# Turning a prompt tile's normalised output behind the next tile's value product

### What is the reference?

```python
s = jnp.einsum('bqhcd,bkhcd->bchqk', qf, kf) * (HEAD_DIM ** -0.5)   # two halves c of 64
s = jnp.where(mask, s + bias, -jnp.inf)
p = jax.nn.softmax(s, axis=-1)
w = p[:, 0] - lam * p[:, 1]
o = jnp.einsum('bhqk,bkhe->bqhe', w, v.astype(jnp.float32))
o = o * lax.rsqrt(jnp.mean(o * o, axis=-1, keepdims=True) + SUBLN_EPS)
o = o * subln_g.astype(jnp.float32) * (1.0 - lam_init)
```

### What was edited?

In the list of steps of the differential kind, `turn_out` of the tile before stood between the turning of a tile's weights (`turns`) and the mixing of the next tile's softmax (`soft` 2). It now stands behind the tile's value product (`product`). The second kind's list is as before.

```diff
--- before.py
+++ after.py
@@ -721,13 +721,14 @@
             out += soft(*one, 1) if one else []
             out += scores(*two) if two else []
             out += turns(it, i)
-            out += [(("turn_out", *tiles[n - 1]), 3)] if n else []
         else:
             out += turns(it, i)
             out += soft(*one, 1) if one else []
             out += scores(*two) if two else []
         out += soft(*one, 2) if one else []
         out += product(it, i)
+        if kind == DIFF and n:
+            out.append((("turn_out", *tiles[n - 1]), 3))
         if i == 1 and it:
             out.append((("store", it - 1), 0))
     if kind == DIFF:
```

### What did one profiled run look like?

One profiled execution on the slowest core, in us unless ns is written; L12 is line 12 of the kernel. 1 busy time (PEld: TensorE's weight loads), 2 busy tenths in 40 slices (PEclk: granted clock), 3 DMA queues, 4 the chain that ended last, 5 costly groups with the idle time before them and its releaser, 6 DMA issues. The chain is left out here.

```text
span 1551.4 us, 26106 instructions
## 1 busy us (share of the span) xinstructions
PE 1337.9 (86%) x8895; PEld 967.1 (62%) x8895; DVE 791.4 (51%) x1042; ACT 661.9 (43%) x1078; POOL 143.2 (9%) x175
## 2 busy tenths in 40 slices
PE   7999999997898889768989898699829999999940
PEld 6878888885665556455656564488616666667620
DVE  3321122103646555546777768644356666666637
ACT  5410221013555555635555565423225565556512
POOL 1000000000000000100000000000011222222025
PEclk9999999998999979988999999799959999999985
DMA  5622432267687858656878794354257997632277
GB/s 200 202 84 73 130 115 85 84 212 228 207 274 252 293 193 301 199 170 207 268 245 306 245 305 160 95 172 162 98 228 282 387 413 280 226 121 109 82 283 252
DMA packets 159645, 319.14 MB, mean 206 GB/s; under 512 B 21816, under 2 KB 50907, under 8 KB 155419
## 3 DMA queue, kind: packets, MB, share of 16 engines
q1 hardware_dynamic: 146666, 274.48, 51.8%
q0 software_dynamic: 7200, 26.22, 4.9%
q10 hardware_dynamic: 5648, 16.78, 2.7%
HBM read 318.79 MB, written 55.77 MB: 241 GB/s over the span
## 5 line engine op out<-in xcount | busy, mean ns | idle before, releaser
L2320 DVE TENSOR_TENSOR w_gate_up_split<-w_gate_up,w_gate_up_split 128x2048 fp32r<-128x2048 f32 x64 | 143.8, 2289 | 116.2 <-ACT w_gate_up_split L2369 116.2
L2274 PE MATMUL gate_up_ps<-w_gate_up_split,slot_rows_T 128*128 128x512 f32 x768 | 185.2, 397 | 14.2 <-DVE slot_rows_T L2328 14.2
L325 PE MATMUL proj_ps<-w_in_split,x_T_hi 128*128 128x512 f32 x576 | 185.9, 399 | 0.0
L2274 PEld LDWEIGHTS gate_up_ps<-w_gate_up_split,slot_rows_T 128*128 128x128 f32 x768 | 142.8, 189 | 47.5 <-DVE slot_rows_T L2328 18.4
L1136 PE MATMUL turns_and_scores_ps<-ident,pages 128*128 128x128 f32 (+1 forms) x1088 | 150.5, 285 | 14.4 <-DVE sample_rest_products L1384 5.3
L1136 PEld LDWEIGHTS turns_and_scores_ps<-ident,pages 128*128 128x128 f32 (+1 forms) x1088 | 125.6, 148 | 52.9 <-issue 52.1
L2369 ACT ACTIVATE w_gate_up_split<-w_gate_up 128x2048 fp32r x64 | 119.0, 1908 | 47.0 <-issue 33.5
L325 PEld LDWEIGHTS proj_ps<-w_in_split,x_T_hi 128*128 128x128 f32 x576 | 108.9, 189 | 25.9
L459 ACT ACTIVATE proj_rows<-proj_ps,sum_squares 128x512 f32<-128x512 f32 x36 | 24.8, 688 | 229.1 <-PE proj_ps L325 229.1
L1300 DVE COPY k_pages_T<-turns_and_scores_ps 128x1024 f32<-128x1024 f32 x64 | 78.2, 1223 | 80.5 <-PE turns_and_scores_ps L1136 80.4
L2296 PE MATMUL expert_out_ps<-w_down,expert_act_T 128*128 x256 | 115.2, 593 | 1.3 <-ACT expert_out L2399 1.3
(11 more groups left out here) (228 smaller groups left out, 1933.2 us busy)
## 6 DMA issues: line engine op xcount, KB each, us to landing
pages<-in_cache_s SPq DMA_DIRECT2D x256, 256.0 KB, 4.4
pages<-in_cache_d SPq DMA_DIRECT2D x226, 256.0 KB, 4.4
w_gate_up<-in_w_gate SPq DMA_DIRECT2D x34, 1024.0 KB, 8.2
w_gate_up<-in_w_up SPq DMA_DIRECT2D x34, 1024.0 KB, 10.1
w_down<-in_w_down SPq DMA_DIRECT2D x34, 1024.0 KB, 12.2
scratch_moe_out<-expert_out ACTq DMA_DIRECT2D x32, 512.0 KB, 4.2
w_in_now<-in_w_in SPq DMA_DIRECT2D x48, 256.0 KB, 2.9
pages_ahead<-in_cache_d SPq DMA_DIRECT2D x30, 256.0 KB, 3.6
```

Of the source, the lines that this page charges most:

```text
L325: last = pe.matmul(pj_ps[:, n % PJ_BANKS, :], h[:, k, at], w[g % 2][:, k, :], start=(k == 0 and m == 0), stop=(k == KC - 1 and m == 2))
L2274: last = pe.matmul(gu_ps[:, u, :], xT[:, u, a, k, :], gu_split[:, u, b, k, :], start=(k == 0 and m == 0), stop=(k == KC - 1 and m == 2))
L2320: dve.tensor_tensor(gu_split[:, u, 1, at, :].rearrange("p k (c n) -> p k c n", c=2), raw[:, at, :, :], gu_split[:, u, 0, at, :].bitcast(F3 ...
```

### What were the times without the change?

| | us |
|---|---|
| median of 3 runs | 1551.6 (1548.72 to 1551.68) |
| the profiled execution's own time | 1553.16 |
| its span in the profile | 1551.4 |
| busy in the span: TensorE (PE) | 1337.9 |
| VectorE (DVE) | 791.4 |
| ScalarE (ACT) | 661.9 |
| GpSimd (POOL) | 143.2 |

### What was predicted before the run?

The prediction took TensorE's list of steps in the first attention stage as the bound: 11 us of transpose waits saved, 3 us given back, 8 us net, so 1551.6 - 8 = 1543.6 us, range 1534 to 1554.

### Faster or slower?

Change in run time: +0.86%.

| | before | with the change |
|---|---|---|
| median | 1551.49 us (6 runs, 1548.22 to 1553.68) | 1564.19 us (6 runs, 1559.96 to 1570.13) |
| ratio | | 1.0086, 95% interval 1.0063 to 1.0110 |
| the profiled execution's own time | 1553.16 | 1564.82 |
| its span | 1551.4 | 1563.0 |
| TensorE busy in the span | 1337.9 | 1344.8 |

The change costs 12.7 us. Busy time in three stretches tells where: up to 365 us, from there to the start of the last copy-out of the first attention stage, and the rest. First the kernel before, then the changed one; the columns are those of the earlier trace rows.

A forecast was written before the change was run, and what follows sets the result against it.

The forecast's parts named there:

- What bounds the kernel there: First attention stage: TensorE is fullest, busy 249.8 of 295 us, so the end moves only as its idle time changes.
- The product fills the wait: On TensorE in the first attention stage, the value product, itself waiting only 0.6 us, fills the transposition's 27.8 us wait.
- the sum: First attention stage: 11 us saved less 3 us given back for early products and short tiles, 8 us net.
- The product covers the mixing in long tiles, and 11 us are saved: Tiles of four blocks and more: product covers mixing, a page step covers more; 11 of about 13 us waiting saved.
- Short tiles lose about half a microsecond each: Tile of two blocks: product 0.80 us against mixing about 0.9; nothing gained, perhaps half a microsecond lost.
- The example: The short tile, called one of two blocks: transpose wait 1.31 us, product 0.80, mixing about 0.9 with small steps.
- The strongest way to the other side: First attention stage: VectorE waits longer for the transpose, its copies and maxima slip; 0.4 us per tile, 1564 us; slower: 0.18.
- the ring of three places: First attention stage: where TensorE would wait for VectorE's slipped page copies and row maxima, 0.4 us in each of 32 tiles.

### Why was the prediction wrong?

**The main cause.** The change moved the step in two lists at once. On TensorE the transposition went behind the value product; on VectorE the normalisation that feeds it went behind the mixing of the next tile's softmax. The second is what costs. With VectorE's new order alone the kernel took 1568.68 us, 1.1% more than before; with the normalisation put back to its old place and the transposition left behind the product it took 1549.29 us, ratio 0.9986 (0.9971 to 1.0000). The changed kernel took 1564.19 us, 12.7 more than before, and all of it lies in the first attention stage. Most of the delay reaches the rest through VectorE's copy-out of the transposed tile, which stands ahead of the next row maxima in VectorE's list: with this copy-out taken behind them, and the normalisation still late, the kernel took 1555.42 us, and about 9.5 of the 12.7 us came back.

**What bounds the kernel there: right in part.** TensorE's list was named as the path, and the transposition's 27.8 us of waiting as the largest part of its idle time. The stage grew by 12.75 us and the stretch behind it not at all, 873.55 us before and 872.40 with the change. But the forecast let the end move only with TensorE's idle time: of the 12.75 us in the profiled executions 5.5 are idle time, and 7.3 are matmuls that took longer. Nor is less waiting at the transposition by itself less idle time. With the early normalisation this wait fell from 27.8 to 4.0 us, but TensorE's idle time in the stage was 47.9 us beside 46.7 before, as other waits grew.

**The product fills the wait: wrong.** The forecast took the product's own wait, 0.6 us, as a sign that it could start at once. It waited so little because the transposition stood ahead of it, while ScalarE copied the turned weights that the product reads: with VectorE's new order alone, the transposition still ahead, the product did not wait for that copy at all. Moved up, it meets the copy: its wait became 13.6 us, the transposition's fell to 16.3, and the two together went from 28.4 to 29.9. In tiles of four blocks and more alone, by the idle times along the stage, the transposition's wait fell from 13.2 to 6.3 us, 7 us in place of the 11 that were taken as saved. The product's wait in the same tiles rose from 0.6 to 10.7 us, where the sum gave back 3 us for it and for the short tiles together.

**The product covers the mixing in long tiles, and 11 us are saved: this is the step that failed.** With the change in tiles of four to eight blocks alone the kernel was 7.1 us slower, ratio 1.0051. The forecast weighed the product, 1.83 us, against the mixing, about 1.7, as if both started together, and counted a page step in between as further cover. But VectorE takes its list in order, and a page step on TensorE is followed by VectorE's copy of the turned page. The normalisation now has ahead of it the mixing and whatever page copies follow it. In one long tile VectorE finished mixing at 505.85, idled 3.64 us until TensorE had turned a page, copied that page for 1.23 us and normalised only then, while TensorE stood for 1.51 us. The 1.51 us that the forecast meant to fill, in a tile of seven blocks before the change, were the same thing: 1.23 us of page copy and 0.28 us of normalisation, behind TensorE's own page step. A product cannot fill a wait that a page step behind it brings about again. With the normalisation put back ahead of the mixing, the transposition of the long tile just told did not wait at all.

**Short tiles lose about half a microsecond each: near in size, but not carried into the sum.** The change in tiles of one to three blocks alone cost 7.1 us over 11 such tiles, 0.64 us each. The sum gave 3 us for them together with the product's waits, less than half of that. The example was misnamed as well: its product of two matmuls is that of a tile of one block, as the one of seven blocks has 14. Which wait makes the loss in these tiles was not separated.

**The strongest way to the other side: it is what happened in part of its mechanism; that its size fits is luck.** It was put at 1564 us, by VectorE waiting longer for the transposition that it copies out, and by row maxima slipping behind that. The figure came from 0.4 us in each of 32 tiles, a price that no row of the trace before gave. VectorE's wait for the transposition did grow from 23.9 to 36.2 us, and ScalarE's for row maxima from 22.1 to 38.7. TensorE met the delay above all at the product, whose wait for ScalarE's copy grew from 0.6 to 13.6 us, and not, as was said, in the ring of three places. With the copy-out taken behind the row maxima, so that they no longer stand behind that wait, the ratio was 1.0017 (1.0000 to 1.0035). But the same wait for row maxima, 41.1 us, stands in the kernel with the early normalisation, which loses nothing. The slipping maxima pass the delay on; the late normalisation makes it.

**What it was not.** The moved step carries a weight, by which the cached-page steps are spread along the list, so the change shifts these too. With the weight left at the old place, so that all other steps stood in their old order, the kernel was as slow as with the change: 1565.40 us. The order of the page steps is not what costs.

**What stays open.** In the profiled executions 7.3 of the 12.75 us are matmuls that ran at a lower granted clock, 0.89 in place of 0.92 over the stage. No run held the clock fixed, so how much of this the scattered waits brought about, and how much is scatter of one execution, is not settled. Executions with an equal clock over their whole span differ by about 10 us all the same: the two of the changed kernel with a granted clock of 0.934 took 1562.09 and 1564.61 us, and the six of the kernel before with that clock, out of 19, took 1552.21 to 1555.16. With the change in long tiles alone, the stage's clock was 0.93 in the profiled execution, and the stage was still 9.05 us longer than before.

### What carries over to other kernels?

Moving a step in a list that several engines share moves it on every one of them; cost it on each engine apart, and ask what the producer's half now stands behind. A result that another engine will wait for is best made as soon as its inputs are there: here moving the producer's half back alone cost 1.1%, and moving the consumer's half alone was worth at most 0.3%. A step that hardly waits may do so only because the step ahead of it waits for the same time. And a wait that is taken from one step can come back at others, so weigh an engine's idle time over the whole stage.

### What did the runs show of the hardware?

TensorE's clock fell and rose within the stage, in every kernel, and its busy time went with it: for the same 2388 matmuls it was 273.43 us in the changed kernel, 266.16 before and 262.56 with the early normalisation, at a granted clock of 0.89, 0.92 and 0.93. It shows on single instructions. The last product of the stage, 16 matmuls of 128x128, in the changed kernel:

```profile
676.78 2.04 PE L1115 MATMUL o_ps<-head_v,weights_T 128*128 128x128 f32 x14 [3.36 <-ACT weights_T L1438]
...
683.06 3.78 PE L1115 MATMUL o_ps<-head_v,weights_T 128*128 128x128 f32 x16 [1.11 <-ACT weights_T L1438]
```

and the same product in the kernel before:

```profile
673.19 2.05 PE L1114 MATMUL o_ps<-head_v,weights_T 128*128 128x128 f32 x16
```

From 682.5 to 685 us the changed kernel's granted clock was 0.50, that is 1.2 GHz; before, from 672.5 to 675, it was 1.00, 2.4 GHz. In the changed kernel the clock had stood at 1.00 up to 677.5 us, and TensorE had been busy for only 0.93 and 0.72 us of the two stretches of 2.5 us ahead of that; from 680 us on it was 0.50. There the slower clock cost one product 1.7 us. The Trainium skill, "TensorE: Matmul & The Clock Gate", section "Terms", says that a monitor of TensorE's busyness gates its clock between half and full rate; the 0.50 here, behind waiting, agrees with it.

It went the other way a little earlier. The product of 12 matmuls, before and then with the change:

```profile
661.80 2.80 PE L1114 MATMUL o_ps<-head_v,weights_T 128*128 128x128 f32 x12
```

```profile
668.51 1.60 PE L1115 MATMUL o_ps<-head_v,weights_T 128*128 128x128 f32 x12 [2.02 <-ACT weights_T L1438]
```

In the kernel before, the clock was 0.50 from 662.5 to 665 us, in the changed one 1.00 from 667.5 to 670, though the product waited there for 2.02 us. So where the clock falls differs from one kernel to the other, and one slow product does not show what a change costs. Over whole executions the difference is small: 0.932 on average in the six runs of the changed kernel (0.927 to 0.937), and 0.935 in 19 runs of the kernel before (0.932 to 0.939).
